# Matmuls without a reader in TensorE's waits at three places of a two-layer decoder trunk

### What is the reference?

```python
def swiglu(h, wg, wu, wd):
    return (jax.nn.silu(h @ wg) * (h @ wu)) @ wd        # dense: 1024 x 2816

def moe_swiglu(h, w_router, wg, wu, wd):                # 8 experts, 1024 x 3584 each
    logits = (h @ w_router).astype(jnp.float32)
    top_v, top_i = lax.top_k(logits, TOP_K)             # TOP_K = 2
    gate = jax.nn.softmax(top_v, axis=-1)
    comb = jnp.sum(jax.nn.one_hot(top_i, N_EXPERTS, dtype=jnp.float32) * gate[..., None], axis=-2)
    out = jnp.zeros_like(h)
    for e in range(N_EXPERTS):
        out = out + comb[..., e:e + 1].astype(h.dtype) * swiglu(h, wg[e], wu[e], wd[e])
    return out

def reference(...):
    for layer in range(DEPTH):
        ...
        x = x + memory_cross_attention(h, m, wq_x[layer], wk_x[layer], wv_x[layer], wo_x[layer])
        h = rms_norm(x, norm_ffn[layer])
        if layer % 2 == 0:
            x = x + swiglu(h, ffn_wg[j], ffn_wu[j], ffn_wd[j])
        else:
            x = x + moe_swiglu(h, moe_router[j], moe_wg[j], moe_wu[j], moe_wd[j])
    return rms_norm(x, norm_final)
```

### What was edited?

A helper `keep_busy(i, n)` issues n bf16 matmuls (128x128 identity against 128x256 of the causal mask) into PSUM bank i; nothing reads what they write, and they wait for nothing. It is called five times: 26 and 14 times one matmul around the second pair of transposes at the dense mixer's entry, 12 between the router's product and the wait for the ranking, 11 between the position counts and the wait for the gather's one-hot matrix, and 40 ahead of the wait for the last down product's operands.

```diff
+            def keep_busy(i, n):
+                for _ in range(n):
+                    mm(bank(i)[:, 0:256], ident_bf[:], causal_bf[:], start=True, stop=True)
...
                     cross_output(0, 1, 1)
+                    keep_busy(4, 26)
                     for h in range(2):
                         pe.wait_ge(xs_half, 2 + h + 1)
                         turn_half(xs, 1, h)
+                    keep_busy(4, 14)
...
             route(1, 1).then_inc(lg_done, 1)
+            keep_busy(6, 12)
 
             pe.wait_ge(member_ready, 1)
             mm(bank(4)[:, 16:32], below_bf[:], member_bf[:], start=True, stop=False, skip_group_check=True)
...
             mm(bank(5)[:, 32:40], ones_bf[:], member_bf[:, E:2 * E], start=False, stop=True).then_inc(pos_done, 1)
+
+            keep_busy(6, 11)
...
             turn(steps)
+            keep_busy(7, 40)
             pe.wait_ge(ma_lo, steps)
```

### What does the profiler show before the change?

The page is one execution under the profiler, slowest core; times in us unless marked ns, Lnnn a source line. Parts: engine busy times, 40 slices in busy tenths (PEclk is TensorE's granted clock), DMA queues, the critical chain, the costliest instruction groups (busy, mean ns, idle before and its releaser), DMA issues.

```text
span 1728.7 us, 21735 instructions
## 1 busy us (share of the span) xinstructions
PE 1641.9 (95%) x8828; PEld 1395.8 (81%) x8828; DVE 1226.9 (71%) x852; ACT 1001.8 (58%) x810; POOL 12.4 (1%) x24
## 2 busy tenths in 40 slices
PE   5989989999797999899999999999999999999996
PEld 5759869999685997788888878888888888888885
DVE  4655545545466545778988888888888888888884
ACT  3544334343445444567766676766767676767662
POOL 0000000000000000000000000000000000000000
PEclk9999999999999999799999999999999999999998
DMA  6614325554560545399999999998998999998981
GB/s 261 244 42 154 147 97 184 191 188 151 195 244 2 191 151 195 147 358 364 358 352 349 351 358 348 348 371 342 376 350 343 364 363 340 370 358 344 351 321 73
DMA packets 35584, 459.71 MB, mean 266 GB/s; under 512 B 4048, under 2 KB 4176, under 8 KB 5456
## 3 DMA queue, kind: packets, MB, share of 16 engines
q1 hardware_dynamic: 34688, 455.52, 69.7%
q0 software_dynamic: 848, 3.48, 0.6%
HBM read 457.94 MB, written 1.05 MB: 266 GB/s over the span
## 4 chain that ended last, share of the span: by engine, by line
issue 59%; PE 33%; DVE 4%; ACT 2%; DMA 1%; SPq 0%; POOL 0%; DVEq 0%; ACTq 0%; POOLq 0%
PE PS L674 9%; PE PS L676 9%; PE PS L675 9%; DVE wlo L1162 1%; PE PS L940 1%; PE PS L912 1%; ACT probs L401 1%; DMA stage<-wl_dram 1%; PE PS L732 1%; PE PS L707 1%; ACT whi L362 1%; PE PS L751 1%; DMA stage<-wm_dram 0%; DVE loA L1180 0%; PE PS L701 0%
## 5 line engine op out<-in xcount | busy, mean ns | idle before, releaser
L1162 DVE TENSOR_TENSOR wlo<-stage,whi 128x4096 fp32r<-128x4096 f32 (+2 forms) x228 | 934.2, 4099 | 291.0 <-ACT whi L362 289.6
L362 ACT ACTIVATE whi<-stage 128x4096 fp32r<-128x4096 f32 (+2 forms) x228 | 768.4, 3371 | 350.8 <-DMA stage<-wm_dram 198.2
L674 PE MATMUL PS<-whi,e_hi 128*128 128x512 f32 x896 | 357.3, 399 | 4.8 <-DVE wlo L1162 4.7
L676 PE MATMUL PS<-whi,e_lo 128*128 128x512 f32 x896 | 351.1, 392 | 0.0
L675 PE MATMUL PS<-wlo,e_hi 128*128 128x512 f32 x896 | 350.5, 391 | 0.0
L674 PEld LDWEIGHTS PS<-whi,e_hi 128*128 128x128 f32 x896 | 169.5, 189 | 39.7 <-DVE wlo L1162 5.1
L676 PEld LDWEIGHTS PS<-whi,e_lo 128*128 128x128 f32 x896 | 169.1, 189 | 36.6
L675 PEld LDWEIGHTS PS<-wlo,e_hi 128*128 128x128 f32 x896 | 169.7, 189 | 33.4
L674 PE MATMUL PS<-whi,a_hi 128*128 128x512 f32 x448 | 175.8, 392 | 6.4 <-DVE wlo L1654 5.1
L675 PE MATMUL PS<-wlo,a_hi 128*128 128x512 f32 x448 | 175.1, 391 | 0.0
L676 PE MATMUL PS<-whi,a_lo 128*128 128x512 f32 x448 | 174.9, 390 | 0.0
(11 more groups left out here) (277 smaller groups left out, 1799.2 us busy)
## 6 DMA issues: line engine op xcount, KB each, us to landing
stage<-wm_dram SPq DMA_DIRECT2D x167, 2048.0 KB, 9.3
stage<-wl_dram SPq DMA_DIRECT2D x20, 2048.0 KB, 7.7
stage<-wf_dram SPq DMA_DIRECT2D x33, 1024.0 KB, 4.8
stage<-wl_dram SPq DMA_DIRECT2D x8, 1816.0 KB, 9.0
w1k<-wl_dram SPq DMA_DIRECT2D x2, 2048.0 KB, 8.0
w1v<-wl_dram SPq DMA_DIRECT2D x2, 2048.0 KB, 12.3
xs<-mem_dram POOLq DMA_DIRECT2D x2, 1024.0 KB, 6.5
stage<-wm_dram SPq DMA_DIRECT2D x2, 1024.0 KB, 5.9
```

The lines of the kernel that those rows point to most:

```text
L362: nc.scalar.activation(whi[slot][:, 0:n], stage[slot][:, 0:n], ACT.Copy).then_inc(w_hi[slot], 1)
L674: mm(out, ah, bh, start=start, stop=False)
L676: return mm(out, al, bh, start=False, stop=stop)
L1162: V.tensor_tensor(wlo[slot][:, 0:n], stage[slot][:, 0:n], f32(whi[slot][:, 0:n]), ALU.subtract).then_inc(w_lo[slot], 1)
```

### How long did it take before?

| | before |
|---|---|
| median of 3 runs (range) | 1734.77 us (1733.58 to 1738.54) |
| profiled execution, its time / its span | 1731.43 / 1728.7 us |
| mean granted clock of TensorE | 0.981 |
| TensorE busy | 1641.9 us (95%) |
| VectorE busy / ScalarE busy | 1226.9 us (71%) / 1001.8 us (58%) |
| 800 to 1200 us (experts): TensorE busy, DMA share, rate | 398.48 of 400 us, 0.94, 356 GB/s |
| 278.4 to 390 us (dense mixer): TensorE busy, DMA share | 111.60 of 111.6 us, 0.53 |

### What was expected?

TensorE waits on other engines' chains, then runs at half clock; only clock can be won. Savings of 2.4 (dense entry), 3.3 (routing) and 1.8 us (last down product) make 7.5 off 1734.8: 1727.3 us, range 1723 to 1732.

### Faster or slower?

About level: a run takes 0.49% less time than it did.

| | before | after |
|---|---|---|
| median of 8 runs each (range) | 1736.87 us (1733.58 to 1744.28) | 1730.3 us (1726.59 to 1732.8) |
| ratio to before, 95% interval | | 0.9951 (0.9933 to 0.9969) |
| profiled execution, its time / its span | 1731.43 / 1728.7 us | 1730.2 / 1728.4 us |
| mean granted clock of TensorE | 0.981 | 0.987 |

The ratio comes to 8.5 us of 1736.87 (0.49%), with an interval from 5.4 to 11.6 us. It is not the quotient of the two medians, which are 6.6 us apart. The two profiled spans differ by only 0.3 us: the profiled execution of before, at 1731.43 us, was faster than any of its timed runs. So the spans can't be compared as wholes; the traces have to be read place by place.

A forecast was written before the change was run, and what follows sets the result against it.

The forecast's parts named there:

- The sum of the places: Dense entry, routing and last down product together: 2.4 + 3.3 + 1.8 = 7.5 us off 1734.8.
- the dense entry: Dense mixer's entry: transposes at full clock save 0.8 us, the products behind about 1.6; 2.4 us stay.
- the routing: Gather and first expert products at full clock: 3.4 and 2.1 us less, of which 3.3 us were counted.
- the last down product: After 5.05 us of waiting, about 3.7 us at half clock: 1.8 us saved, on the path to the end.
- the step on the transposes: Dense entry: the 8 transposes at full clock save 0.8 us and start the chain behind them earlier.
- That this gain stays to the end: Dense entry: TensorE has no gap behind it before the dense mixer ends, so 2.4 us stay.
- the kept part: Routing: the gather's 3.4 us also move the splits and weight loads forward, since these wait for the gathered tokens.
- the clock behind it: First expert products behind the gather: at full clock, 2.1 us less than their 4.20 us.
- their lead: First expert products' 2.1 us: not counted, since getting ahead of the loads only lengthens the later wait for weights.

### Why was the prediction right, and where its steps were off?

The forecast was 1727.3 us, 7.5 us less than 1734.8. Measured were 1730.3 against 1736.87 us, ratio 0.9951 (0.9933 to 0.9969), which is 8.5 us less.

- **The main cause is TensorE's clock.** The filler matmuls keep it at 2.4 GHz over waits after which it had been at 1.2 GHz: the 32 matmuls that gather the first expert's tokens took 6.8 us at granted clock 0.50 before and lie in 3.7 us at 1.00 after. With fillers of 8 columns instead of 256, which kept TensorE busy just as long ahead of the gather (7.72 of 8.60 us against 7.76 of 8.50), the clock fell to 0.50 and the kernel took 1.0002 (0.9984 to 1.0019) of the time before. So being occupied was not what saved the time; the clock was. Over all timed runs its mean was 0.981 before, 0.988 with the change and 0.982 with the 8-column fillers.

  The Trainium skill, "TensorE: Matmul & The Clock Gate", Part 1, "HAM oscillation", puts the cost of throttled time at that time x (1 - 1.2/2.4). By that rule an estimate for the gather's 6.8 us is a cost of 3.4 us; the traces have 6.8 - 3.7 = 3.1, near it.

- **The sum of the places nearly holds, in part by luck.** Said ahead were 2.4 us at the dense entry, 3.3 in the routing, 1.8 at the last down product. From the two traces they are 25.63 - 23.75 = 1.9, 37.79 - 34.12 = 3.7 and 15.52 - 13.91 = 1.6, in sum 7.2. With a second trace without fillers at each place (26.77, 38.27 and 16.34 us) and a second with them (23.76, 34.67 and 13.90), the differences of the means are 2.4, 3.6 and 2.0, in sum about 8.1. In the pair of traces the entry gave less than said and the routing more, and the two errors nearly cancel.

- **Dense entry: the step on the transposes failed.** The prediction let all of their 0.8 us start the products earlier. They took 1.09 instead of 1.72 us, but the products began 6.42 instead of 6.62 us behind the last matmul ahead of the wait: 0.2 us. ScalarE's conversion of the turned tokens starts behind the first transposes already (0.70 instead of 0.90 us after their start), and its own 2.2 us and VectorE's rest don't follow TensorE's clock. The products gave the other 1.7 us. In the trace with only the routing's fillers the low clock lasted longer here (26.77 us for the stretch), which is why the mean comes out at 2.4 after all.

  That this gain stays to the end was said with the reason that TensorE has no gap before the dense mixer ends. The traces nearly bear that out: from the first down matmul TensorE is busy 160.00 of 160 us in all six, and its first wait, 2.33 us for the split `f_lo` near the dense mixer's end, comes 166.5 us behind that matmul both before and after. But from the dense mixer's first down matmul to the router's first the kernel took 414.8 us instead of 413.0: the same matmuls were busy 390.4 instead of 388.8 us. Over the 40 us that hold that wait and the next one, of 6.2 us, the mean clock was 0.83 instead of 0.91, and no fillers stand there. The three traces with fillers at full width at the entry have 414.8, 417.4 and 417.7 us, the three without have 413.0, 415.2 and 411.5. Whether the earlier start brings this about or chance does is not shown. The kernel with the fillers of the entry and of the last product took 5.2 us less than before, with an interval from 1.9 to 8.5, which the last product alone could almost give. That the entry's gain reaches the end is therefore argued and not shown.

- **Routing: the kept part was right, the clock behind it only in some traces.** Right: the faster gather moves the splits and the weight loads (3.3 us earlier), and the end follows. Holding the gather up by 18.5 us made the kernel 20.7 us slower than with the change, uncertain by some 5 us, so the expert stage passed the shift of its start on in full within that uncertainty. With the routing's fillers alone the kernel took 0.996 (0.9943 to 0.9978) of the time before, 7.0 us less, which is more than the 3.1 us that its trace shows at the routing; the rest stays open. Off in the kernel's own trace: the clock was to stay up through the first expert products, and their lead was then to lengthen the later wait for weights. The clock fell once more, to 0.71 over 703.20 to 709.00, behind the gather and a new wait of 0.78 us for the split tokens, and the wait shrank from 4.17 to 3.23 us. It need not fall there: in the trace with the routing's fillers alone the same wait of 0.78 us is followed by clock 1.00, the first expert products are 1.4 us faster than before (16.97 instead of 18.42 us to the next transposes), and the later wait is 4.37 us. The routing as a whole is no shorter for that, 34.67 against 34.12 us. So leaving those products' lead out of the sum was right.

- **Last down product.** The wait ended with VectorE's split as before, 5.65 us behind the last transposes in both kernels, and the 24 products behind it ran at clock 1.00. The gain was 1.6 us in the pair of traces and 2.0 in the means, against 1.8 forecast. The scatter that follows waits 2.52 us more for its operands. No filler stands there, and over the 3.5 us from the start of its 8 matmuls the mean clock was 0.59 before and 0.67 after.

- **The two spans.** That they differ by 0.3 us only is no give-back by the expert stage. Its stretch of 972 us that the change doesn't touch was 5.2 us shorter in the one profiled execution of before than after, but a trace with 8-column fillers, at 976.8 us, and one with no fillers at the routing, at 977.9 us, are as long as the one after. And that execution of before took 1731.43 us where the median is 1736.87, so it was a fast one by about as much. Why it varies from one execution to the next was not settled.

### What carries over to other kernels?

Where TensorE waits some microseconds and then has dense work on the path to the end, look at the granted clock behind the wait. Here fillers won a little under half of the time that the gather had spent at 0.50 (3.1 of 6.8 us), and almost nothing where other engines' work set the next start (0.2 us ahead of the dense products). Fill the wait with matmuls like these, of 256 columns rather than of 8, sized to end just before the operands come. Leave some room, since at half clock they take longer: 12 of them took 1.47 us in one trace and 2.61 in another. Then ask what the faster work releases: here it was the first weight loads of a stage that passed a shift of its start on to the end. Compare single traces place by place, and the kernels by their timed runs: stretches that the change doesn't touch differed by more than any one place gave.

### What did the runs show of the hardware that was not expected?

- Keeping TensorE busy did not keep its clock up. With 88 matmuls of 8 columns around the ranking it was busy 90% of the time (7.72 of 8.60 us), and the mean granted clock was 0.67, the same as in one trace without fillers there (5.41 of 8.60 us busy, 0.67) and below the 0.85 of the kernel before. The gather itself, busy 6.79 of 6.80 us, ran at 0.50 throughout in that trace.
- Where the clock falls differs between executions of the same code: the dense entry's stretch was 25.63 and 26.77 us in two traces without fillers there, and 23.75, 23.76 and 23.75 us in three with them. The stretch from the dense mixer to the router, which has no fillers in any kernel, took 411.5 to 417.7 us in six traces; its matmuls were busy for 387.5 to 393.6 us of it, and the idle time was 24.0 to 24.7 us.
- Fillers can also run while the clock is low and still do their work: in the trace with the routing's alone, the stretch from 693.8 to 702.2 us had a mean clock of 0.80, and the gather behind it had 1.00. So had the first expert products, in the third line, where the whole change had 0.71. The slow fillers made the gather start about 0.45 us later.

```profile
693.80:702.20 8.40, 8.40 (x66) 7.17 (x64) 5.90 (x25) 5.29 (x5) 0.55 (x1) 0.80 0.02 7
702.40:706.20 3.80, 3.80 (x36) 3.71 (x33) 0.83 (x5) 1.51 (x5) 0.00 (x0) 1.00 0.00 0
706.20:712.00 5.80, 5.02 (x23) 4.14 (x23) 5.22 (x8) 5.68 (x7) 0.00 (x0) 1.00 0.02 4
```
